# Order of work at the hand-over to the first span of a feed-forward down product

**Profile.** How to read it: one execution, slowest core, us unless ns; L and a number is a source line. 1 busy time by engine, 2 the same in 40 slices (tenths; PEclk the granted TensorE clock), 3 DMA queues, 4 the chain that set the end, 5 groups by cost and what they waited for, 6 DMA issues and landing times.

```text
span 1100.4 us, 21376 instructions; the slowest of 8 cores (1096.3 to 1100.4 us)
## 1 busy us (share of the span) xinstructions
PE 1075.0 (98%) x8791; PEld 1041.3 (95%) x8791; DVE 604.5 (55%) x1339; ACT 415.5 (38%) x860; POOL 525.6 (48%) x386
## 2 busy tenths in 40 slices
PE   5999999999999999999999999999999999999997
PEld 5999999999999999998999999999877899899997
DVE  4686454454444535538787788982378962222202
ACT  5762333333333333334243434642643452220001
POOL 1167676776776776769789879622010000000000
PEclk8999999999999999999999999999999999999999
DMA  7111133234143143155744451149056357979860
GB/s 214 46 44 54 59 107 112 71 116 117 58 142 91 59 145 88 64 161 202 249 158 134 135 174 40 42 127 260 16 186 198 100 182 231 301 231 284 296 246 21
DMA packets 130771, 152.99 MB, mean 139 GB/s; under 512 B 4488, under 2 KB 109517, under 8 KB 129138
## 3 DMA queue, kind: packets, MB, share of 16 engines
q1 hardware_dynamic: 130081, 146.82, 43.4%
q0 software_dynamic: 448, 4.72, 1.3%
q10 hardware_dynamic: 146, 0.09, 0.0%
HBM read 131.12 MB, written 19.57 MB: 137 GB/s over the span
## 4 chain that ended last, share of the span: by engine, by line
PE 89%; DVE 6%; DMA 2%; ACT 1%; POOL 1%; issue 1%; SPq 0%; DVEq 0%; POOLq 0%; ACTq 0%
PE ps L869 12%; PE ps L864 12%; PE ps L868 12%; PE ps L2145 7%; PE ps L943 5%; PE ps L946 5%; PE ps L947 5%; PE ps L2022 4%; PE ps L2161 4%; PE ps L1767 2%; PE ps L1678 2%; PE ps L824 1%; PE ps L828 1%; PE ps L827 1%; PE ps L1845 1%; DVE x_res L1195 1%
## 5 line engine op out<-in xcount | busy, mean ns | idle before, releaser
L864 PE MATMUL ps<-op_hi_S,home_hi 128*128 128x258 f32 x640 | 180.8, 282 | 1.3 <-ACT st_copy L1039 1.3
L869 PE MATMUL ps<-op_hi_S,home_lo 128*128 128x258 f32 x640 | 181.1, 283 | 0.0
L868 PE MATMUL ps<-op_lo_S,home_hi 128*128 128x258 f32 x640 | 180.1, 281 | 0.0
L943 PE MATMUL ps<-g_hi,home_hi 128*128 128x258 f32 x560 | 159.0, 284 | 2.3 <-issue 2.0
L946 PE MATMUL ps<-g_lo,home_hi 128*128 128x258 f32 x560 | 158.7, 283 | 0.0
L947 PE MATMUL ps<-g_hi,home_lo 128*128 128x258 f32 x560 | 158.6, 283 | 0.0
L1146 DVE TENSOR_TENSOR ps<-st_copy,ps 128x258 f32<-128x258 f32 x120 | 50.6, 429 | 185.8 <-PE ps L869 173.2
L869 PE MATMUL ps<-op_hi_A,home_lo 128*128 128x258 f32 x480 | 135.7, 283 | 0.0
L864 PE MATMUL ps<-op_hi_A,home_hi 128*128 128x258 f32 x480 | 135.5, 282 | 0.0
L868 PE MATMUL ps<-op_lo_A,home_hi 128*128 128x258 f32 x480 | 135.4, 282 | 0.0
L1216 POOL TENSOR_TENSOR home_lo<-home_v,home_hi 128x512 fp32r<-128x512 f32 x80 | 106.5, 1343 | 34.5 <-ACT home_hi L954 34.5
(11 more groups left out here) (418 smaller groups left out, 2437.8 us busy)
## 6 DMA issues: line engine op xcount, KB each, us to landing
g_v<-g_keep SPq DMA_DIRECT2D x35, 516.0 KB, 3.9
g_keep<-st SPq DMA_DIRECT2D x10, 1290.0 KB, 6.9
f_raw<-in_ffn_w_gate SPq DMA_DIRECT2D x22, 512.0 KB, 4.5
f_raw<-in_ffn_w_up SPq DMA_DIRECT2D x22, 512.0 KB, 5.2
ring_b<-in_ffn_w_gate SPq DMA_DIRECT2D x11, 1024.0 KB, 6.9
ring_b<-in_ffn_w_up SPq DMA_DIRECT2D x11, 1024.0 KB, 9.0
ring_b<-in_ffn_w_down SPq DMA_DIRECT2D x11, 1024.0 KB, 6.7
f_raw<-in_ffn_w_down SPq DMA_DIRECT2D x12, 512.0 KB, 4.6
```

Of the source, the lines that this page charges most:

```text
L864: mm = pe.matmul(out, w, xhi[:, k, q], start=self.STARTS[unit] and k == 0, stop=False, skip_group_check=True)
L868: pe.matmul(out, w, xlo[:, k, q], start=False, stop=False, skip_group_check=True)
L869: mm = pe.matmul(out, lo, xhi[:, k, q], start=False, stop=self.STOPS[unit] and k == KH - 1, skip_group_check=True)
L943: mm = pe.matmul(out, whi, xhi, start=(p in self.SPAN_STARTS and i == 0), stop=False, skip_group_check=True)
```

**Old kernel.**

- median of 3 runs: 1108.1 us
- the runs: 1154.37, 1108.1, 1104.65 us
- the profiled execution: 1102.33 us
- its span on the slowest core: 1100.4 us (cores: 1096.3 to 1100.4)
- TensorE (PE) busy: 1075.0 us, 98%
- VectorE (DVE) busy: 604.5 us, 55%
- ScalarE (ACT) busy: 415.5 us, 38%
- GpSimd (POOL) busy: 525.6 us, 48%
- chain that ended last: PE 89%, DVE 6%, DMA 2%

**Task.**

```python
def swiglu_ffn(x, g, w_gate, w_up, w_down):
    h = rmsnorm(x, g)
    return (jax.nn.silu(h @ w_gate) * (h @ w_up)) @ w_down

xp = xp + 0.5 * swiglu_ffn(xp, ffn1_norm[l], ffn1_w_gate[l], ffn1_w_up[l], ffn1_w_down[l])
```

**Modification.** In the last chunk and the first span, four queues change their order, and one piece of work changes its engine.

- The DMA queue (SP) issues the first two weight loads of the span before it waits for the store of `st`; before, they stood behind that wait.
- ScalarE copies the second half of T2 and forms the second SiLU of the first gate half (`part(1)`, `silu_first(1)`) ahead of the highs of the span's first two weight tiles, and the two SiLUs of the second gate half ahead of operand 1's high and the highs of weight tiles 2 and 3.
- VectorE forms the lows of the span's first two weight tiles, ahead of the up sums; GpSimd did this before. The operand lows 0 and 1 each move one place back in the last chunk, and those of the first span one product back, so that the fourth product holds two. The three second sums (S1, S2, S4) move from the first product of the span (j = 3, 5, 7) to the second (j = 7) and the third (j = 3 and 7).
- GpSimd begins the first span with the sums T1 and T2, and waits for VectorE's second low before its own first.

```diff
--- before.py
+++ after.py
@@ -275,6 +275,10 @@
         x_stats = at("x_stats", [P, 3, 16], max(f_end, st_end))
 
 
+
+        def span_block(i, name):
+            r, h = int(name[1]) - 1, int(name[2]) - 1
+            return span_raw[i][:, r, 512 * h:512 * h + 512]
 
         KVW = 4 * KC * D_KV
         wkv_raw = at("wkv_raw", [P, KC, D_KV], A22_AREA)
@@ -765,11 +769,11 @@
                 def weights(q, i, r):
                     sp.dma_start(span_raw[i][:, r:r + 1, :], self.wd[:, bass.ds(4 * q + 2 * STAGED[0] + 2 * i + r, 1), :]).then_inc(w_landed[r], 16)
                 def first_operands():
-                    sp.wait_ge(self.stored, 16 + 16 * (2 * self.N_STAGED - 1))
                     sp.wait_ge(*self.product_done(self.LAST, 1, self.GATE1, 1))
                     weights(0, 1, 0)
                     sp.wait_ge(*self.sum_done(self.LAST, 1, self.W_T4))
                     weights(0, 0, 0)
+                    sp.wait_ge(self.stored, 16 + 16 * (2 * self.N_STAGED - 1))
                     operand(0, 0)
                     weights(0, 1, 1)
                     sp.wait_ge(*self.low_done(self.LAST, 1, self.UP2))
@@ -1042,17 +1046,14 @@
                         act.activation(st_silu[s][:, :], ps[:, 6 + s, 0:QW], ACT.Silu).then_inc(self.acted, 1)
                     part(0)
                     silu_first(0)
+                    part(1)
+                    silu_first(1)
                     if end:
                         span_high(0, 0)
                         span_high(0, 1)
-                    part(1)
-                    silu_first(1)
                     after, ca = (g + 1, 0) if c else (g, 1)
                     if end:
                         operand_high(0, 0)
-                        operand_high(0, 1)
-                        span_high(0, 2)
-                        span_high(0, 3)
                     else:
                         self.direct_high(act, after, ca, self.GATE1)
                         self.direct_high(act, after, ca, self.GATE2)
@@ -1060,6 +1061,9 @@
                         act.wait_ge(*self.event(g, c, "gate_second%d" % s))
                         act.activation(st_copy[:, s, :], ps[:, 2 + s, 0:QW], ACT.Silu).then_inc(self.acted, 1)
                     if end:
+                        operand_high(0, 1)
+                        span_high(0, 2)
+                        span_high(0, 3)
                         operand_high(0, 2)
                         for m in range(4, 6):
                             span_high(0, m)
@@ -1130,6 +1134,7 @@
                     dve.wait_ge(*self.operand_at(self.operand_split, q, p))
                     dve.tensor_tensor(g_lo[p][:, :, :], g_v[p][:, :, :], g_hi[p][:, :, :].bitcast(F32),
                                       ALU.subtract).then_inc(self.operand_low, 1)
+                SUMS_AT = [(1, 7), (2, 3), (2, 7)]
                 def second_sum(g, n):
                     name, out, a, b, op, known = (("S1", 0, 0, 2, ALU.add, "gated_first1"), ("S2", 1, 1, 0, ALU.subtract, "S1"),
                                                   ("S4", 4, 3, 1, ALU.add, "S2"))[n]
@@ -1154,14 +1159,18 @@
                     for s in range(2):
                         evict("gate_first%d" % s, V[s], V[s], rs_first[s], ALU.mult, self.event(g, c, "gate_first_sum%d" % s))
                     if end:
-                        operand_low(0, 0)
+                        dve.wait_ge(*past(self.low, self.span_unit(0)))
+                        for i in range(2):
+                            dve.wait_ge(*self.span_high(0, i))
+                            dve.tensor_tensor(span_lo[i][:, :], span_block(i, self.SPAN_WEIGHTS[0]), span_hi[i][:, :].bitcast(F32),
+                                              ALU.subtract).then_inc(self.low[0], 1)
                     for s in range(2):
                         evict("up_second_sum%d" % s, V[s], st_copy7[:, s, :], X[s], ALU.add,
                               self.product_done(g, c, self.W_T1, s), self.act_done(g, c, "silu_first%d" % s))
                     for s in range(2):
                         evict("up_second%d" % s, V[s], V[s], rs_second[s], ALU.mult, self.event(g, c, "up_second_sum%d" % s))
                     if end:
-                        operand_low(0, 1)
+                        operand_low(0, 0)
                     for s in range(2):
                         evict("gate_second_sum%d" % s, W[s], parts[s], Z[s], ALU.add, self.product_done(g, c, self.W_T4, s))
                         evict("gate_second%d" % s, W[s], W[s], rs_second[s], ALU.mult, self.event(g, c, "gate_second_sum%d" % s))
@@ -1174,7 +1183,7 @@
                     for s in range(2):
                         evict("gated_first%d" % s, first[:, s * QW:(s + 1) * QW], Z[s], silus[s], ALU.mult, self.event(g, c, "up_first%d" % s))
                     if end:
-                        operand_low(0, 2)
+                        operand_low(0, 1)
                     if c == 0:
                         evict("S3", st[:, 2, :], st[:, 1, :], st[:, 0, :], ALU.subtract, self.event(g, 0, "gated_first1"))
                     elif not end:
@@ -1184,7 +1193,9 @@
                     last = q == SPANS - 1
                     for p in range(7):
                         for j in range(8):
-                            if j == 4 and p < 4:
+                            if q == 0 and (j == 4 and p < 4 or (p, j) == (3, 6)):
+                                operand_low(q, p + (3 if j == 6 else 2))
+                            elif j == 4 and p < 4:
                                 operand_low(q, p + 3)
                             elif j == 4 and not last:
                                 operand_low(q + 1, p - 4)
@@ -1194,8 +1205,8 @@
                             x = x_res[:, m0 + j // 2, c0:c0 + QW]
                             dve.scalar_tensor_tensor(out=x, in0=ps[:, self.SPAN_BANKS[j], 0:QW], scalar=0.5, in1=x,
                                                      op0=ALU.mult, op1=ALU.add).then_inc(self.added, 1)
-                            if q == 0 and p == 0 and j in (3, 5, 7):
-                                second_sum(self.LAST, (j - 3) // 2)
+                            if q == 0 and (p, j) in SUMS_AT:
+                                second_sum(self.LAST, SUMS_AT.index((p, j)))
                             if last and p >= 4 and j % 2:
                                 self.nxt.low(dve, p - 4, j // 2)
                 def down_add(i, mb, tt, bank):
@@ -1261,12 +1272,9 @@
                         ahead(g + 1, 0)
                 def span_low(q, m):
                     name, i = self.SPAN_WEIGHTS[m // 2], m % 2
-                    src = span_t[name][i][:, :] if name in span_t else span_v[m % 7][:, :] if name[0] == "T" else block(i, name)
+                    src = span_t[name][i][:, :] if name in span_t else span_v[m % 7][:, :] if name[0] == "T" else span_block(i, name)
                     pool.wait_ge(*self.span_high(q, m))
                     pool.tensor_tensor(span_lo[m % 7][:, :], src, span_hi[m % 7][:, :].bitcast(F32), ALU.subtract).then_inc(self.low[0], 1)
-                def block(i, name):
-                    r, h = int(name[1]) - 1, int(name[2]) - 1
-                    return span_raw[i][:, r, 512 * h:512 * h + 512]
                 def span_sum_of(q, i, name, a, b, op, *waits):
                     m = 2 * self.SPAN_WEIGHTS.index(name) + i
                     for known, value in waits:
@@ -1278,22 +1286,25 @@
                 def span(q):
                     first = q == 0
                     t1, t2 = span_t["T1"], span_t["T2"]
-                    for m in (0, 1):
-                        span_low(q, m)
+                    if not first:
+                        for m in (0, 1):
+                            span_low(q, m)
                     for i in range(2):
-                        span_sum_of(q, i, "T1", block(i, "B12"), block(i, "B11"), ALU.subtract, self.span_landed(0, q),
+                        span_sum_of(q, i, "T1", span_block(i, "B12"), span_block(i, "B11"), ALU.subtract, self.span_landed(0, q),
                                     self.product_done(self.LAST, 1, self.W_T2, 1) if first else self.span_low(q - 1, 9))
                     for i in range(2):
-                        span_sum_of(q, i, "T2", t1[i][:, :], block(i, "B22"), ALU.subtract, self.span_landed(1, q),
+                        span_sum_of(q, i, "T2", t1[i][:, :], span_block(i, "B22"), ALU.subtract, self.span_landed(1, q),
                                     self.span_sum_done(q, "T1", i))
+                    if first:
+                        pool.wait_ge(*self.span_low(q, 1))
                     for m in (2, 3):
                         span_low(q, m)
                     for i in range(2):
-                        span_sum_of(q, i, "T3", block(i, "B22"), block(i, "B12"), ALU.subtract)
+                        span_sum_of(q, i, "T3", span_block(i, "B22"), span_block(i, "B12"), ALU.subtract)
                     for m in (4, 5):
```

(2 more changed lines are left out.)

**After the run.** Change in run time: +0.67%.

The changed kernel is slower: 1112.59 to 1113.05 us against 1104.39 to 1108.1 us, a ratio of 1.0067 with a 95% interval of 1.0049 to 1.0086, some 7 us. Its page begins, and has the row of the first matmul group of the spans in its costliest groups, as follows; before, the same group had 2.3 us of idle time ahead of it.

A forecast was written before the change was run, and what follows sets the result against it. TensorE bounds the kernel, 98% of the span busy. About 5 us won at the hand-over (1.3 + 2.05 + 1.7), less 2 to 3 us given back, nets about 2.5 us: 1103 us, range 1097 to 1109.

The forecast's parts named there:

- what the late sums delay: First span: last second sum ends at 522 to 524 us, before near 517.47; second span's loads come some 5 us later.
- 2 to 3 us given back: Second span's start: loads some 5 us later come due about when an earlier TensorE wants them, costing 2 to 3 us.
- the half clock after a stop: Right after the first span's first matmul: granted clock 0.66 over five microseconds, costing 1.7 us, expected back.
- the gain at the hand-over: Hand-over to the first span: 1.3 + 2.05 + 1.7, about 5 us won back, first span starting near 501.
- The way to the slower side: Second span: late store delays it by more than 5 us, with VectorE's two operand lows on top; then about 1109 us.
- VectorE's two operand lows in the fourth product: First span's fourth product: load on VectorE on top of the late store's delay, in the case of about 1109 us.

**Why the prediction was wrong.**

The cause of the outcome: moving the three second sums from the first to the second and third product of the first span delays the store of their results (from 515.9 to 523.6 us, medians of the cores), and the loads of the second span stand behind that store on one DMA queue. They arrive after they are wanted, TensorE stands for 9.2 us in all on the slowest core and runs some microseconds at half clock. With the sums alone moved, the kernel before took 1113.6 to 1114.0 us in place of 1103.5; with the changed kernel's store issued behind those loads, and all else kept, it took 1101.0 to 1103.5.

- **Right in kind, too small in size: what the late sums delay.** The prediction said that the last sum would end at 522 to 524 us, some 5 us later than before, and that the loads behind its store would come later by about as much. The sum ended at 523.17 on core 0. On core 5, from which the earlier time had been read, it ended at 525.12, 7.65 us later, and the median of the store's issue moved by 7.7. The time from there to the second span's weights was nearly what it had been, 19.9 us (523.20 to 543.10, core 0) against 18.6 (core 5). The store was issued at 523.20, a 1,152 KB load at 523.58 and the operand's load at 524.11; they took 7.2, 11.5 and 13.7 us to land, so they were there in the order of their issue. The Trainium skill, "DMA: Bandwidth & Descriptors", section "Two DMAs through the same engine are not ordered", says that within one queue of a DMA engine descriptors start in order. The trace is in keeping with it.
- **Wrong, and what decided: how much slack those loads had.** The prediction forecast 2 to 3 us given back, at the second span's start, and so a net gain of 2.5 us. It took TensorE's need at the second span's start as the time at which the loads are due. But VectorE's program puts the low of the second span's first operand in the middle of the first span's fifth product, and behind it the adds that free TensorE's banks, so the operand was due there. The timelines of VectorE and ScalarE before, on core 5, show how close it was:

```profile
533.17 0.43 DVE L1195 SCALAR_TENSOR_TENSOR x_res<-ps,x_res 128x258 f32<-128x258 f32 x1 [0.28 <-PE ps L947]
533.51 1.23 DVE L1131 TENSOR_TENSOR g_lo<-g_v,g_hi 128x1032 fp32r<-128x1032 f32 x1
...
531.50 1.07 ACT L1023 ACTIVATE g_hi<-g_v 128x1032 fp32r<-128x1032 f32 x1 [0.38 <-DMA g_v<-g_keep]
```

  ScalarE's high of that operand waited for the load there and ran to 532.57, and VectorE came to the low at 533.51: a slack of about 1 us (0.1 to 1.4 us between the two on the eight cores). The prediction, with 2 to 3 us lost of a delay of some 5, reckoned with 2 to 3 us of it, and that for a TensorE that comes earlier. The delay of 7.7 us therefore went almost whole into the time: VectorE stood 8.05 us before that low on core 0, and TensorE's longest stop, behind it, was 6.71 us. The place of the low is not the cause by itself: with it moved behind the adds, TensorE stopped at the second span's start instead, and the kernel took 1115.2 us, because the weights on the same queue were late too and further lows still stood ahead of adds; an order without any such low was not tried.
- **Left out: the clock.** The prediction counted the half clock after a stop as something to be won back at the hand-over, and gave the new stop no such price. After the 6.71 us stop on core 0 the granted clock was 0.50 from 540.58 to 545 and 0.86 from there to 551, which is about 3 us by the busy time in the two stretches. Matmuls started 0.215 us apart behind the stop and 0.12 us apart ahead of it. The Trainium skill, "TensorE: Matmul & The Clock Gate", section "What's actually happening", has two levels, 1.2 and 2.4 GHz. The trace agrees.
- **Too large: the gain at the hand-over.** The prediction summed two waits (1.3 us at the second half of T1, 2.05 us at the span's first matmul) and a spell of low clock (1.7 us) to 5 us, from core 5 alone. On that core they came back as summed: its first span started at 501.75 in place of 505.07, with the clock at 1.00 behind it. But over the eight cores the first span started only 2.6 us earlier (median 502.7 to 500.1). Core 5 had the latest hand-over of the eight (505.1; the others 501.1 to 504.2), the longest wait at T1, which three cores did not have at all, and a low clock that only four cores showed. With the second span's first loads put ahead of the store, so that nothing was given back, the spans ended 2.8 us earlier and the kernel was faster by 0.16% (interval 0.03 to 0.30%), 1.8 us: that is what the change is worth with the loads so placed.
- **The way to the slower side** that the prediction named, a second span held up by the late store, is the one that happened; its 1109 us was too low, for the delay, the slack and the clock above. VectorE's two operand lows in the fourth product, which it added to this, cost little: with the sums early and those lows in place, TensorE's stops for VectorE in the spans were 1.2 to 1.7 us in sum on the four cores read, against 0.2 to 1.7 before.

**What to carry to other kernels.**

A small operation that only prepares a store is not free to move: ask what stands behind that store on its queue, and put loads that do not need the store ahead of it. The due time of a load is not the start of the stage that uses it but the first instruction, on any engine that works in order, that waits for it; how long its input has been ready when the engine comes to it (here 1 us) is the slack. And a gain read from the slowest core's rows should be read from the other cores as well before it is added up.

**What was not expected of the hardware.**

Stops of about the same length left different clocks behind them. Before, all eight cores stood 2.0 to 2.5 us at the hand-over; core 5's clock was then 0.66 over five microseconds and 0.83 over ten, while that of core 0, whose first span started at 501.25, stayed at 1.00:

```profile
505.00:515.00 10.00, 9.93 (x70) 9.96 (x71) 9.99 (x16) 3.43 (x5) 10.00 (x7) 0.83 0.39 126
```

```profile
500.00:505.00 5.00, 3.75 (x31) 3.78 (x32) 4.48 (x10) 2.77 (x5) 5.00 (x5) 1.00 0.83 232
```

The first row is core 5, the second core 0, both of the kernel before. Cores 2, 4, 5 and 6 had the lower clock, 0, 1, 3 and 7 kept the full one. The earlier wait at T1 does not tell them apart: core 1 had 0.9 us of it and kept its clock, core 4 had none and lost it. What does was not tried.
